# A streaming encoder step on eight cores: another order for the first ten loads, the closing row added by TensorE, eleven raw slots and one high buffer

### What is the reference?

```python
h = _rms_norm(x, g_mix); z = h @ w_in
a, b, q, k, v, qi, ki, wi, ga, gb = jnp.split(z, SPLIT_POINTS, axis=-1)
ki = _layer_norm(ki, idx_ln_g, idx_ln_b)
...
limit = (qpos // CHUNK + 1) * CHUNK
admissible = kpos[None, :] < limit[:, None]
score = jnp.einsum('qh,qhl->ql', wi * (IDX_HEADS ** -0.5), jax.nn.relu(logits))
score = jnp.where(admissible, score, -jnp.inf)
_, sel = lax.top_k(score, topk)
...
m = sigmoid(ga) * (silu(layer_norm(conv(u))) @ w_conv_out) + sigmoid(gb) * (attn_o @ w_attn_out)
x = x + m @ w_out
h = _rms_norm(x, g_ffn)
x = x + (silu(h @ w_gate) * (h @ w_up)) @ w_down
```

### Which lines change?

The first ten loads are issued in the order 0, 1, 2, 3, 5, 4, 6, 8, 7, 9 of the units (5 is the indexer unit, 8 the first key unit), and the second half of `x_rest` follows unit 2 instead of unit 1. The reduction of the squares of `x_rest` on VectorE moves from ahead of all steps to behind unit ki - 3. `key_bias` is loaded as one row instead of being spread over 128 partitions, and TensorE adds it to the summed scores with a product by a row of ones; VectorE then copies where it added. `role` becomes a column of `vecs`. There are eleven raw slots instead of ten, and one high buffer instead of two.

```diff
--- before.py
+++ after.py
@@ -12,7 +12,7 @@
 P = 128
 CHUNK = 64
 CORES = 8
-RING_RAW, RING_HI = 10, 2
+RING_RAW, RING_HI = 11, 1
 AHEAD = 4
 K_BUFS, CK_BUFS = 3, 2
 NU = 512
@@ -97,6 +97,10 @@
 
     def follow(unit, step, arg=0):
         after[unit].append((step, arg))
+
+
+    load_order = [0, 1, 2, 3, 5, 4, 6, 8, 7] + list(range(9, N + RING_RAW + 1))
+    assert sorted(load_order[:RING_RAW]) == list(range(RING_RAW))
 
 
 
@@ -128,6 +132,7 @@
             follow(e, "up", i)
             follow(e + 2, "act", i)
     ki = end["ki", 0]
+    follow(ki - AHEAD + 1, "sum_rest")
     follow(ki, "rstd")
     follow(ki + 1, "ki_T")
     follow(ki + 6, "kiT")
@@ -284,18 +289,17 @@
         w_hi = sb("w_hi", [P, RING_HI, UNIT], f32r)
 
         ident, ones, fold = sb("ident", [P, P]), sb("ones", [P, P]), sb("fold", [P, P])
-        vecs = sb("vecs", [P, 2 * KD + 3 * KC + 2])
+        vecs = sb("vecs", [P, 2 * KD + 3 * KC + 3])
         G_MIX = vecs[:, 0:KD]
         CONV_B, LN_G, LN_B = (vecs[:, KD + j * KC:KD + (j + 1) * KC] for j in range(3))
         IDX_G, IDX_B = (vecs[:, KD + 3 * KC + j:KD + 3 * KC + j + 1] for j in range(2))
-        G_FFN = vecs[:, KD + 3 * KC + 2:]
+        G_FFN = vecs[:, KD + 3 * KC + 2:2 * KD + 3 * KC + 2]
+        IS_PROMPT = vecs[:, 2 * KD + 3 * KC + 2:]
         slots = sb("slots", [P, a["slots"].shape[1]], mybir.dt.uint32)
         idx_m = sb("idx_m", [P, 2])
         conv_w = sb("conv_w_sb", [P, KC, TAPS])
         hist = sb("hist", [P, KC, PAD])
-        role = sb("role", [P, 1])
-        IS_PROMPT = role[:, 0:1]
-        key_bias = sb("key_bias_sb", [P, SK])
+        key_row = sb("key_row", [1, SK])
         prior = sb("prior", [P, PAST])
         eps = sb("eps", [P, 1])
         std, var, rstd, tmp = sb("std", [P, 2]), sb("var", [P, 2]), sb("rstd", [P, 2]), sb("tmp", [P, 2])
@@ -516,8 +520,9 @@
 
             for j in range(2):
                 sp.dma_start(x_tail[:, 8 * j:8 * j + 8, :], a["x_tail"][j]).then_inc(x_in[j], 16)
-            queued[1] += [("load_rest", 0), ("load_rest", 1)]
-            for n in range(N + RING_RAW + 1):
+            queued[1].append(("load_rest", 0))
+            queued[2].append(("load_rest", 1))
+            for n in load_order:
                 if n < N:
                     load_unit(n)
                 for step, arg in queued[n]:
@@ -747,7 +752,10 @@
                 pe.wait_ge(folded, 2)
                 pe.wait_ge(idx_added, PAIRS)
                 wait_free(("score", 0))
-                mm(S[:, 0:SK], fold[:], score[:], start=True, stop=True).then_inc(score_summed, 1)
+
+                pe.wait_ge(bias_in, 16)
+                mm(S[:, 0:SK], fold[:], score[:], start=True, stop=False)
+                mm(S[:, 0:SK], ones[0:1, :], key_row[:], start=False, stop=True).then_inc(score_summed, 1)
 
             def u_T(_):
                 pe.wait_ge(u_ready, 1)
@@ -874,13 +882,12 @@
                 sc.wait_ge(x_in[j], 16)
                 fn(sq_tail[:, 8 * j:8 * j + 8, :], x_tail[:, 8 * j:8 * j + 8, :], ACT.Square).then_inc(x_squared, 1)
             sc.dma_start(slots[:], a["slots"]).then_inc(slots_in, 16)
-            sc.dma_start(role[:], a["role"]).then_inc(bias_in, 16)
             for j in range(2):
                 sc.wait_ge(x_rest_in[j], 16)
                 fn(sq_rest[:, 8 * j:8 * j + 8, :], x_rest[:, 8 * j:8 * j + 8, :], ACT.Square).then_inc(x_squared, 1)
             for j in range(2):
                 rounded(2 + j, x_rest, rest)
-            sc.dma_start(key_bias[:], a["key_bias"][0].partition_broadcast(P)).then_inc(bias_in, 16)
+            sc.dma_start(key_row[:], a["key_bias"]).then_inc(bias_in, 16)
 
             def rstd_(_):
                 sc.wait_ge(sums_read, 2)
@@ -1096,7 +1103,9 @@
                 scaled(2 + j, x_rest, x_rest)
             for j in range(2):
                 h_low(2 + j, x_rest, slice(0, REST))
-            over_channels(ssx[:, 0:REST], sq_rest[:], squares_summed)
+
+            def sum_rest(_):
+                over_channels(ssx[:, 0:REST], sq_rest[:], squares_summed)
 
             def rstd_(_):
                 dve.wait_ge(sums_done, 1)
@@ -1145,7 +1154,6 @@
             def kiT_(_):
                 dve.wait_ge(kiT_done, 1)
                 dve.wait_ge(ki_in, 16)
-                dve.wait_ge(bias_in, 32)
                 v.tensor_scalar(kiT[:, OWN:SK], S[:, KEYS - T:KEYS], IDX_G, IDX_B, ALU.mult, ALU.add)\
                     .then_inc(kiT_ready, 1)
 
@@ -1177,8 +1185,7 @@
 
             def score_(_):
                 dve.wait_ge(score_summed, 1)
-                dve.wait_ge(bias_in, 32)
-                v.tensor_tensor(score[:], S[:, 0:SK], key_bias[:], ALU.add).then_inc(score_ready, 1)
+                v.tensor_copy(score[:], S[:, 0:SK]).then_inc(score_ready, 1)
                 dve.wait_ge(score_ready, 1)
 
             def removed(dst):
@@ -1358,8 +1365,8 @@
                 dve.wait_ge(gain_copied, 2)
                 v.tensor_tensor(h2[:, j, :], B[j][:], g_final[:, j, :], ALU.mult).then_inc(y_by_g, 1)
 
-            steps = {"rstd": rstd_, "ki_T": ki_T, "kiT": kiT_, "qi_T": qi_T, "q_T": q_T, "idx": idx, "score": score_,
-                     "top": top,
+            steps = {"sum_rest": sum_rest, "rstd": rstd_, "ki_T": ki_T, "kiT": kiT_, "qi_T": qi_T, "q_T": q_T, "idx": idx,
+                     "score": score_, "top": top,
                      "bias": bias_, "cab": cab, "u_T": u_T, "tap": tap_, "ln_mean": ln_mean, "ln_var": ln_var, "k": k_,
                      "v": v_,
                      "scores": scores, "probs_T": probs_T, "o_T": o_T, "co": co, "m": m_, "x1": x1_, "up": up,
...
-    shared["vecs"] = arr(np.concatenate(per + twice + [by_partition(np.asarray(g_ffn)[0])], 1))
+    vecs = np.concatenate(per + twice + [by_partition(np.asarray(g_ffn)[0])], 1)
...
-        own["role"] = np.full((P, 1), float(prompt), np.float32)
+        own["vecs"] = arr(np.concatenate([vecs, np.full((P, 1), float(prompt), np.float32)], 1))
```

### What does the profiler show before the change?

One profiled execution on the slowest core, in us unless ns is written; L12 is line 12 of the kernel. 1 busy time (PEld: TensorE's weight loads), 2 busy tenths in 40 slices (PEclk: granted clock), 3 DMA queues, 4 the chain that ended last, 5 costly groups with the idle time before them and its releaser, 6 DMA issues.

```text
span 903.3 us, 8618 instructions; the slowest of 8 cores (895.9 to 903.3 us)
## 1 busy us (share of the span) xinstructions
PE 723.4 (80%) x3671; PEld 330.7 (37%) x3671; DVE 210.8 (23%) x333; ACT 125.5 (14%) x154; POOL 26.1 (3%) x32
## 2 busy tenths in 40 slices
PE   5899999999999999999986668676666666666664
PEld 3464544565667656655322112121111111111311
DVE  4452545778333322431201000000000000000001
ACT  3211212212233213621001000000000000000001
POOL 3001100000000100000000000000000000000000
PEclk9999989999999999999989999999999999999999
DMA  8999999999999999999999999999999999999995
GB/s 261 340 336 335 332 332 340 325 337 331 297 300 301 324 339 328 291 320 337 330 341 340 336 344 341 342 338 340 343 342 341 332 340 344 338 335 343 338 339 182
DMA packets 46275, 295.30 MB, mean 327 GB/s; under 512 B 8800, under 2 KB 9056, under 8 KB 11166
## 3 DMA queue, kind: packets, MB, share of 16 engines
q1 hardware_dynamic: 44286, 294.55, 97.6%
q10 hardware_dynamic: 576, 0.20, 0.1%
q0 software_dynamic: 1376, 0.01, 0.1%
HBM read 297.47 MB, written 1.71 MB: 331 GB/s over the span
## 4 chain that ended last, share of the span: by engine, by line
DMA 48%; PE 47%; DVE 2%; issue 1%; SPq 1%; ACT 1%; DVEq 0%
DMA w_raw<-in_w_gate 16%; PE A L658 14%; DMA w_raw<-in_w_down 13%; DMA w_raw<-in_w_up 9%; PE H L632 4%; PE B L658 4%; PE H L622 3%; DMA w_raw<-in_w_k 3%; PE H L634 3%; PE H L633 3%; DMA w_raw<-in_w_down_last 3%; PE H L623 3%; PE H L624 3%; DMA w_raw<-in_w_o 3%; PE H L682 3%; PE A L682 2%
## 5 line engine op out<-in xcount | busy, mean ns | idle before, releaser
L682 PE MATMUL H<-w_raw,h_own 128*64 128x512 f32 x640 | 156.1, 610 | 86.8 <-DMA w_raw<-in_w_up 46.9
L658 PE MATMUL A<-w_raw,h_tail 128*64 128x512 f32 x512 | 125.7, 623 | 10.4 <-DMA w_raw<-in_w_conv 9.6
L682 PEld LDWEIGHTS H<-w_raw,h_own 128*64 128x64 f32 x640 | 39.1, 136 | 201.4 <-DMA w_raw<-in_w_up 82.1
L658 PE MATMUL B<-w_raw,act 128*64 128x512 f32 x320 | 77.3, 604 | 41.9 <-DMA w_raw<-in_w_down 41.7
L1049 DVE TENSOR_TENSOR w_lo<-w_raw,w_hi 128x2048 fp32r<-128x2048 f32 (+1 forms) x33 | 74.8, 2267 | 89.2 <-ACT w_hi L857 88.9
L1345 DVE SCALAR_TENSOR_TENSOR hid<-H,rstd,silu_t 128x512 f32<-128x512 f32 (+1 forms) x6 | 4.2, 706 | 327.9 <-PE H L682 285.4
L857 ACT ACTIVATE w_hi<-w_raw 128x2048 fp32r<-128x2048 f32 (+1 forms) x33 | 62.3, 1888 | 96.8 <-DMA w_raw<-in_w_k 41.7
L622 PE MATMUL H<-h_hi,w_hi 128*128 128x256 f32 x256 | 74.1, 290 | 0.9 <-issue 0.9
L623 PE MATMUL H<-h_lo,w_hi 128*128 128x256 f32 x256 | 72.3, 282 | 0.0
L624 PE MATMUL H<-h_hi,w_lo 128*128 128x256 f32 x256 | 72.3, 282 | 0.0
L658 PEld LDWEIGHTS A<-w_raw,h_tail 128*64 128x64 f32 x512 | 33.5, 140 | 76.6 <-issue 61.4
(11 more groups left out here) (246 smaller groups left out, 494.0 us busy)
## 6 DMA issues: line engine op xcount, KB each, us to landing
w_raw<-in_w_gate SPq DMA_DIRECT2D x40, 1024.0 KB, 28.9
w_raw<-in_w_up SPq DMA_DIRECT2D x40, 1024.0 KB, 29.0
w_raw<-in_w_down SPq DMA_DIRECT2D x40, 1024.0 KB, 29.2
w_raw<-in_w_k SPq DMA_DIRECT2D x16, 1024.0 KB, 13.6
w_raw<-in_w_v SPq DMA_DIRECT2D x16, 1024.0 KB, 10.9
w_raw<-in_w_q SPq DMA_DIRECT2D x16, 1024.0 KB, 12.1
w_raw<-in_w_ga SPq DMA_DIRECT2D x16, 1024.0 KB, 8.7
w_raw<-in_w_gb SPq DMA_DIRECT2D x16, 1024.0 KB, 9.0
```

The source lines that it names most:

```text
L658: done = mm(out[j][halves[h], :], own, raw[:, quarter(2 * j + h)], start=start and name != "down", stop=stop and name != "down")
L682: done = mm(out[halves[h], :], own[:, 2 * u + kk, :], raw[:, quarter(2 * kk + h)], start=start and kk == 0, stop=stop and kk == 1)
```

### How fast was the old version?

| what | before |
|---|---|
| median of 3 runs (lowest to highest) | 905.43 us (904.34 to 906.27) |
| the profiled execution: its own time | 905.45 us |
| its span on the slowest core, core 3 | 903.3 us (cores: 895.9 to 903.3) |
| busy: PE, DVE, ACT | 723.4, 210.8, 125.5 us |
| bytes moved, mean rate over the span | 295.30 MB, 327 GB/s |
| chain that ended last, by engine | DMA 48%, PE 47%, DVE 2%, ACT 1% |
| PE in the 40 slices of the span | `5899999999999999999986668676666666666664` |
| GB/s in slices 9 to 20 | 337 331 297 300 301 324 339 328 291 320 337 330 |
| GB/s in slices 34 to 39 | 344 338 335 343 338 339 |
| PE, line 658, waiting for `w_conv` loads before 480 us | 9.6 us in 4 waits, the longest 5.7 us |

### Did it help?

The kernel now needs 1.1% more time.

| what | before | after |
|---|---|---|
| median, measured in the same comparison | 905.71 us (8 runs) | 916.61 us (7 runs) |
| ratio | 1 | 1.0113, 95% interval 1.01 to 1.0125 |
| the profiled execution: its own time | 905.45 us | 914.05 us |
| its span on the slowest core, core 3 | 903.3 us | 912.0 us |
| GB/s in slices 9 to 20 | in the table of before | 336 335 294 267 282 310 333 316 260 312 330 312 |

The change made the kernel slower by 1.13%, 10.2 us of 905.7 (the interval is 9.1 to 11.3 us).

The account below looks back on a forecast made before the run. TensorE was taken to bound the kernel until 455 us, then the weight loads. Bare gaps 4, late key copies 5, slot -3.1 and start -1 gave +4.9 us: 910.3 us, range 902.5 to 917 us.

Parts of the forecast that it names:

- the dependent waits: Attention stage: key copies behind the subtraction in VectorE's order end late for TensorE; some six places, 1 to 1.5 us each, +5 us.
- the eleventh slot: At the handover at 455 us: loads one unit further ahead, one load of 1 MB at 339 GB/s comes off, -3.1 us.
- What bounds the kernel: Waits run through TensorE until 455 us, then weight loads; in attention TensorE and the raw ring are full, so TensorE stops move the end.
- The bare gaps: Between split units: copy and subtraction, about 4.3 us, exceed two plain units, 3.58 us; 0.8 or 0.3 us each, +4 us.
- The high buffer as a whole: Attention stage, one high buffer instead of two: 4 us of bare gaps and 5 us of late key copies, 9 us.
- The start: Before the indexer-key transposes: TensorE's 2.3 us wait for VectorE shrinks, but the next key split waits for the high buffer; -1 us.
- The sum: Whole kernel: 4 + 5 - 3.1 - 1 = +4.9 us, so 910.3 us; slower 0.70, within 0.2% 0.12, faster 0.18.

### Why was the prediction wrong: the dependent waits were put at half their size, and at the wrong steps?

**The main cause of the measured outcome.** The kernel became 10.2 us slower (ratio 1.0113, 1.01 to 1.0125) because of the single buffer for high parts. With this one number changed in the kernel before, and nothing else, it took 919.06 us, 12.9 us more. The new order of loads with the closing row on TensorE, alone, made it 2.8 us faster (ratio 0.9969, 0.9951 to 0.9987), and the eleventh slot gave about 1 us. Sum: 12.9 - 2.8 - 1 = 9.1 us, the measured change within the intervals. TensorE's new waits, 14.4 us between 200 and 440 us, are 4.8 us of waiting for the parts of a split unit and 9.6 us of waiting for other steps that stand behind the late subtraction in VectorE's program.

**What bounds the kernel (right on most cores, in part on the slowest).** The prediction said that TensorE is full in the attention stage, the weight ring full behind it, so that a stop of TensorE moves the end. On core 3, from which this was read, TensorE's idle time in 200 to 440 us went from 3.3 to 17.7 us, the loads from 317 to 304 GB/s, and the end from 903.3 to 912.0 us. But core 3 was the slowest in that one execution. In 14 other executions of the kernel before, core 4 took 903.2 us on average and every other core 896.4 to 897.6 us. Core 4 moves more bytes (299.74 against 295.30 MB), and in this window it moved 339 GB/s, the same as in its load-bound part (480 to 890 us), with TensorE full as well. There both were at their limit, and a stop of TensorE moved the end only in part, as the paragraph on the high buffer shows.

**The bare gaps (right).** The prediction said that ScalarE's copy and VectorE's subtraction, 4.3 us in a row behind the split unit ahead, don't fit in the 3.58 us of two plain units, and gave this 4 us. The trace shows 4.38 us from the end of one split unit to the start of the next and seven waits of 0.2 to 1.2 us, 4.8 us in all. The Trainium skill, in "Perfetto Trace Analysis", section "Optimization Strategy", says that the same gap repeating on the engine that should be saturated can mean that buffers are too few. This trace agrees: the gap of 0.56 and then 0.89 us came back at the second and the third unit of a group of values, in both of two groups.

**The dependent waits (the step that failed).** The prediction had the right mechanism, that steps behind the subtraction in VectorE's program are late, but counted six places and 5 us, from the key copies alone. It was nine waits with 12.9 us, 9.6 us more than the 3.3 us of before. The key copies, the only steps it had counted, made almost none of it: the one wait that ended with a key copy was 1.5 us before and 1.4 us after. It had left out the value copies (two waits of 1.65 and 2.27 us on the product of probabilities and values), the query copies (1.2 us ahead of the first scores), the mean of the layer norm (2.4 us where it was 1.4 before), the softmax steps (1.0 and 0.5 us), and the copy of the attention output, for which scores of later pairs waited 2.3 us where it was 0.5 before (in one of these two waits the key copies stood between the subtraction and that copy). Once the subtraction stood behind these steps in VectorE's program, with the single buffer left as it was, they fell to 1.7 us and the kernel took 907.85 us: 8.2 of the 10.2 us were back, although that order made a new wait of 4.8 us elsewhere; TensorE's idle time in the window fell by 5.7 us, and the rest of the 8.2 us was not followed. So most of the loss is not the time of copy and subtraction but what is queued behind them on an engine that stands idle while it waits for them (8.79 us ahead of one subtraction).

**The high buffer as a whole (9 us forecast, 12.9 measured).** The time of the slowest core shows less than the other cores lost. With the single high buffer alone core 4 went from 903.2 to 915.0 us (means of 14 and of 4 executions), 11.8 us, and the other seven lost 15.3 to 19.6 us. The traces of these two kernels show where. From the closing copy of the scores to the merge step core 0 went from 278.6 to 297.4 us and core 4 from 278.6 to 297.8 us. On core 0, 14.0 us of the 18.8 are idle time of TensorE, and 4.8 us are longer busy time for the same instructions, of which a lower granted clock is a part (the last section has such a place). From the merge step to the end core 0 went from 454.2 to 455.0 us and core 4 from 458.2 to 452.9 us. So core 4 got 5.3 us back behind the stage. That its loads, at their limit before, get ahead while TensorE stops fits this, but no run tests it alone. In the profiled execution of the kernel before, cores 2 and 3 had 282.8 and 282.7 us for the stage, 4.1 us more than the others; a lower granted clock (0.84 and 0.88) in 330 to 350 us explains about 2.8 us of it.

**The eleventh slot (3.1 us forecast).** Two pairs of kernels that differ by the slot alone measured 1.0122 with ten and 1.0113 with eleven, and 1.0143 with ten and 1.0132 with eleven: about 1 us each. From the merge step to the end the spans were 3.8 us shorter in one pair and 1.0 us in the other. In the mean of all eight cores the same pairs give more: 912.3 us with ten slots and 910.5 us with eleven in one (not measured side by side), and in the other 16.8 us above the kernel before with ten and 13.6 us with eleven. So the slot gives some 2 to 3 us on the average core, near the forecast. On the slowest core, where the time is taken, its worth is left open between nothing and 4 us. One reason why it could be below a full load was not tested: as TensorE was late, part of what the slot would give had come back without it (merge to end took 455.8 us before and 452.6 us with one high buffer and ten slots, means of five cores).

**The start (1 us forecast).** The order of the loads and the later reduction let the first key unit start 3.7 us sooner with two high buffers (mean of cores 0, 2, 3, 4 and 6: 47.8 against 51.5 us), and 2.0 us sooner with one (49.5 us); with one high buffer and the old order it started at 52.8 us, so with one buffer too the new order gave 3.3 us. This term was too small, by 1 to 2 us on the other side of the error.

**The sum.** 4 + 5 - 3.1 - 1 = +4.9 us was forecast. Measured piece by piece it is 12.9 - 1 - 2.8 = +9.1 us. The direction was right, and the size missed by the dependent waits; that the two gains together came near their forecast (3.8 against 4.1 us) is chance, as the slot gave less and the start more.

### What carries over to other kernels?

When a buffer of a ring is taken away, don't only compare the producer's time with the gap: list, for each engine that now waits, everything that stands behind the wait in its program, and find for each item who needs it and when. Here the items behind the wait cost twice the gap itself (9.6 against 4.8 us), and a different order of the same instructions took most of them away. When moving such a step back, look at what it is now behind: one key copy that waited for a later step of TensorE cost 4.8 us. And read the core that is slowest in most executions, not only the one of the profile: here the two differ in whether the loads wait for TensorE.

### What did the hardware show that I had not expected?

Three waits of TensorE, of 2.27, 2.45 and 4.8 us, came with a lower granted clock for a few us, which adds to their cost. In the kernel after, core 0 waited 2.27 us until 350.07 us, and the next 10 us had a granted clock of 0.67 (the lower of the two levels, 1.2 instead of 2.4 GHz, for two thirds of them), which is 10 x (1 - 0.67) = 3.3 us of work. On core 3 its wait of 2.45 us ended at 372.18 us, and 370 to 380 us had 0.83. Windows of core 0 (stretch, us, PE busy, clock, DMA share, GB/s), and then of core 3 with the later subtraction, around its wait of 4.8 us:

```profile
340.00:350.00 10.00, 7.80 (x35) 0.99 0.98 321
350.00:360.00 10.00, 9.93 (x62) 0.67 0.73 274
360.00:370.00 10.00, 10.00 (x74) 1.00 0.85 311
```

```profile
190.00:200.00 10.00, 10.00 (x71) 1.00 0.99 333
200.00:210.00 10.00, 5.21 (x29) 0.66 1.01 341
210.00:220.00 10.00, 9.60 (x54) 1.00 0.98 326
```

Core 0 of the kernel before had 1.00 in the first of these windows of time. The Trainium skill, in "TensorE: Matmul & The Clock Gate", section "What's actually happening", has the lower level belong to an idle engine and the higher one to a busy engine; these two places agree. The same wait of 2.27 us on core 3 of the kernel after had no drop behind it, and neither had the wait of 2.45 us on core 0. Not every drop is of this kind: core 2 of the kernel before fell to 0.84 and 0.88 while TensorE was busy throughout, and core 3 with it; these are the rows of core 2:

```profile
330.00:340.00 10.00, 10.00 (x40) 0.84 1.00 333
340.00:350.00 10.00, 10.00 (x74) 0.88 1.01 334
```

What lowered the clock there is left open.
